# The first stage of a hybrid trunk kernel turned inside out: rows kept, weights passing by, fp32r passes

### What does this kernel compute?

```python
h = rms_norm(x, norm_mix_w)                       # x: 1024 tokens x 1024
proj = h @ w_in                                   # w_in: 1024 x 2728
q_a, k_a, v_a, z_a, a_a, b_a, c_q, c_kv, k_r = split(proj)   # 512 x4, 4, 4, 384, 256, 32
qkv = silu(causal_conv(concat[q_a, k_a, v_a], conv_w))       # 4 taps along the tokens
q, k = l2_norm(q) * 128**-0.5, l2_norm(k)         # per head of 128 channels, 4 heads
o_a = rms_norm(chunk_gated_delta_rule(q, k, v, g(a_a), sigmoid(b_a))) * silu(z_a)
o_b = mla(rms_norm(c_q) @ w_uq, rms_norm(c_kv) @ w_ukv, rope(k_r), ...)
x = x + concat[o_a, o_b] @ w_out
x = x + moe_ffn(rms_norm(x, norm_ffn_w))          # top 4 of 32 experts
out = rms_norm(x, norm_final_w)
```

### What was edited?

`project` now keeps the turned rows of all 1024 tokens, split into `hT_hi` and `hT_lo` (fp32r). The weights come in 48 units of 128 rows of w_in and at most 512 columns, are multiplied by the norm's gain and split by ScalarE (high) and VectorE (low), and share two pairs of buffers that later groups overwrite. Every float32 product becomes three fp32r passes. The order is: for each of eight token tiles the a, b, c_q, c_kv and k_r columns; then for each of 12 heads of q, k and v its 128 channels for 1024 tokens in two banks of 512, with convolution, silu, turning back and store by head; then z by token tile. Scratch tiles lie in the output buffers of mix, and the constants are loaded again at the end. Counters that nobody waits for share one semaphore.

```diff
@@ -198,292 +198,476 @@
-        w_in = sb("w_in_sb", [P, KD, D_IN])
-        hT = [sb(f"hT{u}", [P, KD, P]) for u in range(2)]
-        pQKV = [own.enter_context(nc.psum_tensor(f"pQKV{n}", [P, 4, P], F32)) for n in range(3)]
+        hT_hi, hT_lo = (sb(f"hT_{n}", [P, KD, SEQ], F32R) for n in ("hi", "lo"))
+        wide = [sb(f"w_wide_{n}", [P, KD, D_IN - A0], F32R) for n in ("hi", "lo")]
+        narrow = [sb(f"w_narrow_{n}", [P, KD, GW], F32R) for n in ("hi", "lo")]
...
+        room = m.gdn_o[:].rearrange("p t w -> p (t w)")
+        x_in, h = [room[:, D_MODEL * u:D_MODEL * u + D_MODEL] for u in range(2)], room[:, 2 * D_MODEL:3 * D_MODEL]
+        room = m.attn_o[:].rearrange("p t w -> p (t w)")
+        taps = [room[:, (CONV + SEQ) * u:(CONV + SEQ) * u + CONV - 1 + SEQ] for u in range(2)]
+        conv = [room[:, 2 * (CONV + SEQ):2 * (CONV + SEQ) + SEQ], h]
+        raw = [x[:, GW * n:GW * n + GW] for x in (m.const[:], room) for n in range(4)]
...
+        pQ = [own.enter_context(nc.psum_tensor(f"pQ{n}", [P, 512], F32)) for n in range(2)]
+        pB = [own.enter_context(nc.psum_tensor(f"pB{n}", [P, 4, P], F32)) for n in range(2)]
+        pZ = [own.enter_context(nc.psum_tensor(f"pZ{n}", [P, 512], F32)) for n in range(2)]
...
+        units = [(where, k, at, col, width) for where, at, col, width in (
+            (wide, 0, A0, CKV0 - A0), (wide, CKV0 - A0, CKV0, D_IN - CKV0), (narrow, 0, 0, GW), (wide, 0, GW, GW),
+            (narrow, 0, 2 * GW, GW), (wide, 0, 3 * GW, GW)) for k in range(KD)]
+        UNITS_C, HEADS = 2 * KD, 3 * GH
...
+            def load_next(n):
+                sp.wait_ge(w_split, n - 7 if n < UNITS_C + 4 else n - 3)
+                load_unit(sp, n)
...
+            def store_head(c):
+                if c < 2 * GH:
+                    pool.wait_ge(l2_ms, c + 1)
+                    pool.sem_inc(pool_turn, 1)
+                    pool.tensor_tensor(l2_rs[c % 2][:], l2_ss[c % 2][:], power[:], ALU.pow).then_inc(l2_root, 1)
+                    pool.wait_ge(gout_dve, 2 * c + 2)
+                else:
+                    pool.wait_ge(gout_act, 2 * (c - 2 * GH) + 2)
                 pool.sem_inc(pool_turn, 1)
+                pool.dma_start(m.gdn_in.rearrange("(t p) f -> p t f", p=P)[:, :, c * P:(c + 1) * P], gout[c % 2]).then_inc(stored[c % 2], 16)
...
+            def split(n):
+                k = units[n][1]
+                act.wait_ge(raw_in[n % 8], 16 * (n // 8) + 16)
+                act.activation(unit_at(0, n), raw_at(n), ACT.Copy, scale=norm_w[:, k:k + 1]).then_inc(w_high, 1)
...
+            def take_h(i):
+                for b in range(2):
+                    act.wait_ge(hT_psum, 2 * i + b + 1)
+                    act.copy(hT_hi[:, 4 * b:4 * b + 4, i * P:(i + 1) * P], pT[b][:]).then_inc(hT_high, 1)
...
+            def take_taps(c, half):
+                act.wait_ge(qkv_psum, 2 * c + half + 1)
+                if c >= 2:
+                    act.wait_ge(conv_step, 2 * CONV * (c - 1))
+                at = CONV - 1 + 512 * half
+                act.copy(taps[c % 2][:, at:at + 512], pQ[half][:]).then_inc(taps_ready, 1)
+            def silu(c, half):
+                act.wait_ge(conv_step, 2 * CONV * c + CONV * (half + 1))
+                cols = conv[c % 2][:, 512 * half:512 * half + 512]
+                act.activation(cols, cols, ACT.Silu).then_inc(silu_ready, 1)
+            def take_back(c):
+                for half in range(2):
+                    act.wait_ge(back_psum, 2 * c + half + 1)
+                    if c < 2 * GH:
+                        if half == 0 and c >= 2:
+                            act.wait_ge(l2_root, c - 1)
+                        if half == 0:
+                            act.wait_ge(l2_sq, NT * c)
+                        for t in range(4):
+                            at = P * (4 * half + t)
+                            act.activation(squares[:, at:at + P], pB[half][:, t, :], ACT.Square,
+                                           accum_out=l2_ss[c % 2][:, 4 * half + t:4 * half + t + 1]).then_inc(l2_sq, 1)
+                    else:
+                        if half == 0:
+                            act.wait_ge(stored[c % 2], 16 * (c // 2))
+                        act.copy(gout[c % 2][:, 4 * half:4 * half + 4, :], pB[half][:]).then_inc(gout_act, 1)
...
+            def normalise(i):
+                dve.wait_ge(ss_ready, i + 1)
+                dve.tensor_scalar(ss[i % 2][:], ss[i % 2][:], 1.0 / D_MODEL, EPS, ALU.mult, ALU.add).then_inc(ms_ready, 1)
+                dve.wait_ge(rs_ready, i + 1)
+                dve.wait_ge(hT_psum, 2 * i)
+                dve.tensor_scalar(h, x_in[i % 2], rs[i % 2][:], None, ALU.mult).then_inc(h_ready, 1)
+            def split(n):
+                dve.wait_ge(w_high, n + 1)
+                k = units[n][1]
+                dve.scalar_tensor_tensor(out=unit_at(1, n), in0=raw_at(n), scalar=norm_w[:, k:k + 1], in1=unit_at(0, n).bitcast(F32),
+                                         op0=ALU.mult, op1=ALU.subtract).then_inc(w_split, 1)
+            def take_h(i):
+                for b in range(2):
+                    at = (slice(None), slice(4 * b, 4 * b + 4), slice(i * P, (i + 1) * P))
+                    dve.wait_ge(hT_high, 2 * i + b + 1)
+                    dve.tensor_tensor(hT_lo[at], pT[b][:], hT_hi[at].bitcast(F32), ALU.subtract).then_inc(hT_low, 1)
+            def take_c(i):
+                dve.wait_ge(c_sq, 2 * i + 2)
+                dve.tensor_scalar(c_ss[:, 0:1], c_ss[:, 0:1], 1.0 / Q_LORA, EPS, ALU.mult, ALU.add)
+                dve.tensor_scalar(c_ss[:, 1:2], c_ss[:, 1:2], 1.0 / KV_LORA, EPS, ALU.mult, ALU.add).then_inc(c_ms, 1)
+                dve.tensor_copy(m.ab[:, i:i + 1, :], pZ[i % 2][:, 0:2 * GH].unsqueeze(1))
+                dve.tensor_copy(m.k_rope[:, i:i + 1, :], pQ[i % 2][:, KV_LORA:KV_LORA + ROPE].unsqueeze(1))
+                dve.wait_ge(c_root, i + 1)
+                dve.wait_ge(cT_psum, i)
+                dve.tensor_scalar(cn[:, 0:Q_LORA], pZ[i % 2][:, CQ0 - A0:CKV0 - A0], c_rs[:, 0:1], None, ALU.mult)
+                dve.tensor_scalar(cn[:, Q_LORA:], pQ[i % 2][:, 0:KV_LORA], c_rs[:, 1:2], None, ALU.mult).then_inc(cn_ready, 1)
+            def take_cT(i):
+                cols = slice(i * P, (i + 1) * P)
+                dve.wait_ge(cT_psum, i + 1)
+                dve.tensor_tensor(m.cqT[:, :, cols], pB[0][:, 0:KQ, :], over_width(qn_w[:], P), ALU.mult)
+                dve.tensor_tensor(m.ckvT[:, :, cols], pB[1][:, 0:KKV, :], over_width(kvn_w[:], P), ALU.mult).then_inc(cT_done, 1)
+            def convolve(c, half):
+                dve.wait_ge(taps_ready, 2 * c + half + 1)
+                if c >= 2:
+                    dve.wait_ge(back_psum, 2 * (c - 2) + half + 1)
+                out = conv[c % 2][:, 512 * half:512 * half + 512]
+                for tap in range(CONV - 1, -1, -1):
+                    src = taps[c % 2][:, 512 * half + tap:512 * half + tap + 512]
+                    if tap == CONV - 1:
+                        done = dve.tensor_scalar(out, src, conv_w[:, c, tap:tap + 1], None, ALU.mult)
+                    else:
+                        done = dve.scalar_tensor_tensor(out=out, in0=src, scalar=conv_w[:, c, tap:tap + 1], in1=out,
+                                                        op0=ALU.mult, op1=ALU.add)
+                    done.then_inc(conv_step, 1)
+                    dve.wait_ge(conv_step, 2 * CONV * c + CONV * half + CONV - tap)
...
+            def mean_back(c):
+                dve.wait_ge(l2_sq, NT * (c + 1))
+                dve.tensor_scalar(l2_ss[c % 2][:], l2_ss[c % 2][:], EPS, None, ALU.add).then_inc(l2_ms, 1)
+            def take_back(c):
+                dve.wait_ge(l2_root, c + 1)
+                if c >= 2:
+                    dve.wait_ge(stored[c % 2], 16 * (c // 2))
                 for half in range(2):
+                    dve.scalar_tensor_tensor(out=gout[c % 2][:, 4 * half:4 * half + 4, :], in0=pB[half][:],
+                                             scalar=GDK ** -0.5 if c < GH else 1.0,
+                                             in1=over_width(l2_rs[c % 2][:, 4 * half:4 * half + 4], P),
+                                             op0=ALU.mult, op1=ALU.mult).then_inc(gout_dve, 1)
...
+            for i in range(NT):
+                if i >= 1:
+                    take_c(i - 1)
+                if i + 1 < NT:
+                    take_h(i + 1)
+                if i + 2 < NT:
+                    normalise(i + 2)
+                if i >= 2:
+                    take_cT(i - 2)
+                if i >= 4:
+                    split(UNITS_C + 2 * (i - 4))
+                    split(UNITS_C + 2 * (i - 4) + 1)
+            take_c(NT - 1)
+            take_cT(NT - 2)
+            dve.wait_ge(zeroed, 3)
+            for c in range(HEADS):
+                if c >= 1:
+                    convolve(c - 1, 1)
+                if c == 1:
+                    take_cT(NT - 1)
+                if 2 <= c < 2 * GH + 2:
```

(263 more changed lines are left out.)

150 lines of the change are left out of this document (48 added, 102 removed).

### Where does the old version spend its time?

One profiled execution on the slowest core, in us unless ns is written; L12 is line 12 of the kernel. 1 busy time (PEld: TensorE's weight loads), 2 busy tenths in 40 slices (PEclk: granted clock), 3 DMA queues, 4 the chain that ended last, 5 costly groups with the idle time before them and its releaser, 6 DMA issues. The chain is left out here.

```text
span 2905.7 us, 41910 instructions
## 1 busy us (share of the span) xinstructions
PE 2612.6 (90%) x13662; PEld 2091.3 (72%) x13662; DVE 1873.4 (64%) x2604; ACT 1312.7 (45%) x1653; POOL 339.5 (12%) x269
## 2 busy tenths in 40 slices
PE   6999958888888796899999999999999999999993
PEld 4877857777777453677877877777787777778772
DVE  2444455555555445777687777778777777776884
ACT  1122223232233220566556556556655655665563
POOL 0000011111111212010101001001100100101010
PEclk9999989999999897899999999999999999999997
DMA  5110020000000321887787688778868877876876
GB/s 198 44 43 25 18 73 15 14 14 14 14 14 4 124 72 63 302 290 260 243 295 273 225 283 280 252 264 287 273 219 292 267 259 267 278 262 228 301 250 247
DMA packets 229510, 519.20 MB, mean 179 GB/s; under 512 B 28912, under 2 KB 29040, under 8 KB 228448
## 3 DMA queue, kind: packets, MB, share of 16 engines
q1 hardware_dynamic: 209808, 465.55, 45.3%
q0 software_dynamic: 14464, 42.00, 5.9%
q10 hardware_dynamic: 5200, 11.17, 1.0%
HBM read 485.56 MB, written 43.32 MB: 182 GB/s over the span
## 5 line engine op out<-in xcount | busy, mean ns | idle before, releaser
L2194 DVE TENSOR_TENSOR w_lo<-raw,w_hi 128x2048 fp32r<-128x2048 f32 x400 | 904.3, 2289 | 231.6 <-ACT w_hi L2070 231.5
L2070 ACT CAST w_hi<-raw 128x2048 fp32r<-128x2048 f32 x400 | 747.6, 1905 | 41.5 <-DMA raw<-in_w 33.4
L1909 PE MATMUL eH<-w_hi,x_hi 128*128 128x512 f32 x1056 | 420.2, 398 | 0.0
L1910 PE MATMUL eH<-w_lo,x_hi 128*128 128x512 f32 x1056 | 419.9, 398 | 0.0
L1911 PE MATMUL eH<-w_hi,x_lo 128*128 128x512 f32 x1056 | 415.3, 393 | 0.0
L1909 PEld LDWEIGHTS eH<-w_hi,x_hi 128*128 128x128 f32 x1056 | 198.7, 188 | 48.0
L1911 PEld LDWEIGHTS eH<-w_hi,x_lo 128*128 128x128 f32 x1056 | 198.5, 188 | 48.0
L1910 PEld LDWEIGHTS eH<-w_lo,x_hi 128*128 128x128 f32 x1056 | 198.8, 188 | 45.2
L1909 PE MATMUL eY<-w_hi,act_hi 128*128 128x512 f32 x528 | 222.2, 421 | 4.4 <-DVE act_lo L2255 4.0
L1873 POOL DMA_INDIRECT y<-act_y,main_places x33 | 52.7, 1596 | 1428.4 <-ACT act_y L2152 790.6
L1911 PE MATMUL eY<-w_hi,act_lo 128*128 128x512 f32 x528 | 211.9, 401 | 0.0
(11 more groups left out here) (388 smaller groups left out, 4128.4 us busy)
## 6 DMA issues: line engine op xcount, KB each, us to landing
raw<-in_w SPq DMA_DIRECT2D x402, 1024.0 KB, 6.8
w_in_sb<-in_w_in ACTq DMA_DIRECT2D x4, 2048.0 KB, 15.0
gdn_in<-gout POOLq DMA_DIRECT2D x8, 1024.0 KB, 4.2
x_in<-in_x SPq DMA_DIRECT2D x8, 512.0 KB, 3.4
w_out_sb<-in_w_out SPq DMA_DIRECT2D x2, 2048.0 KB, 10.5
x<-in_x SPq DMA_DIRECT2D x8, 512.0 KB, 4.0
h_rows<-h SPq DMA_DIRECT2D x8, 512.0 KB, 2.6
y<-x SPq DMA_DIRECT2D x8, 512.0 KB, 3.5
```

The source lines that it names most:

```text
L1909: pe.matmul(out, hi, w_hi[s][:, at:at + 512], start=start, stop=False)
L1910: pe.matmul(out, hi, w_lo[s][:, at:at + 512], start=False, stop=False)
L2070: hi_act.mark(act.copy(w_hi[u % SPLIT][:], raw[u % RAW][:]), f"u{u}")
L2194: lo_dve.mark(dve.tensor_tensor(w_lo[u % SPLIT][:], raw[u % RAW][:], w_hi[u % SPLIT][:].bitcast(F32), ALU.subtract), f"u{u}")
```

### How long did it take before?

| | us |
|---|---|
| median of three runs (2909.49 to 2912.55) | 2912.23 |
| the profiled execution | 2907.59 |
| its span | 2905.7 |
| first matmul of `project` at about | 28 |
| first instructions of the next stage, mix | 373.8 |
| TensorE busy in the span | 2612.6 (90%) |
| VectorE busy in the span | 1873.4 (64%) |
| mean granted TensorE clock | 0.966 |

### Faster or slower?

Faster: a run takes 2.9% less time than it did.

| | us |
|---|---|
| after, median of 4 runs (2822.83 to 2828.08) | 2827.14 |
| before, median of 4 runs beside them (2908.68 to 2912.55) | 2910.86 |
| ratio, 95% interval | 0.971 [0.9693, 0.9727] |
| profiled execution after; its span | 2828.08; 2826.2 |
| mix starts at, before and after | 373.79; 285.93 |

The kernel became 83.7 us faster, inside the predicted range and 10 us more than the predicted 74. The stage `project` became 87.9 us shorter.

The account below looks back on a forecast made before the run. The prediction took the first stage to be bound by TensorE and summed 72 (products) + 8 (start) + 6 (end) - 12 (new waits) = 74 us saved, so 2838 us, with a range of 2822 to 2862.

Parts of the forecast that it names:

- The products: First stage on TensorE: the four product groups, 309.6 us before, take 238 us as fp32r passes, 72 us less.
- The start: Start of the first stage: small weight units let first products start at about 12 us; 8 us gained despite splitting 16 units.
- The end: End of the first stage: last store is a 256 KB piece of z, not a tile's normalise, root and store; 6 us.
- The new wait: First pass over the tiles: turning c_q back waits for VectorE's previous evacuation, about 2 us in six tiles, 12 us lost.
- The strongest risk: Head phase: engines lock into a 19 us chain per head, not 12; 84 us lost, about 2922 us; slower overall 0.03.
- the stages behind: Stages after the first: they do not change, so what the first stage saves is saved in the end.

### Why was the prediction right, and which of its terms were off?

**The main cause: three fp32r passes of 512 columns are cheaper than one float32 product.** The prediction said that the first stage is bound by TensorE and took the gain from the price of the products, and this held. With float32 products put back into the new order, and nothing else, the kernel took 2879.5 us in place of 2827.1: the passes are worth 52 us of the 84. In the trace a pass of 512 columns starts every 0.23 us, so three take 0.68 to 0.70 us, against two float32 records of 0.434 us, 0.87 us, in the new order, or four 128-column products of 0.227 us (174.5 us for 768), 0.91 us, in the old. The Trainium skill, "FP8 and Floating Point Precision", section "TensorE Precision Notes", counts four passes through the array for a true float32 product; the ratio here, 0.87 to 0.23, is 3.8, and agrees.

**The width of a pass is what makes them cheap, and the new order gives it.** With the passes for q, k and v cut to 128 columns, as in the old tiles, the kernel took 2949.0 us in its one run, slower than before the change. A pass of 128 columns starts every 0.11 us and not every 0.058 us, a quarter of 0.23, while a float32 product does fall with its width, from 0.87 us to 0.227. Each pass brings a load of 128 weight columns, and these loads were busy for 377 of TensorE's 387 us, so they probably set the pace; that it is they, and not another fixed cost of a pass, was not shown. The Trainium skill, "TensorE: Matmul & The Clock Gate", section "LDWEIGHTS (loading the stationary operand)", puts a load at its columns over 1.2 GHz, 107 ns for 128; the distance measured here, 0.11 us, agrees, though a load's record in the trace is 0.19 us long and lies over the next.

**The products: 72 us forecast, 65 to 68 measured.** The forecast priced all four groups at 238 us (its 134 and 45 us go by 0.2325 us a pass; 0.23 would give 132.5 and 44.2); they measured 244.9, of 309.6 before. The first ten passes started every 0.33 us in place of 0.18 for 392 columns, which is 1.7 us of the gap. Part of the rest is how it is counted: the groups' busy times lie over those of the turning by up to 10.6 us (272.3 of sum for 261.6 of work), and TensorE's work as a whole fell by 67.9 us.

**The start: 8 us forecast, 14.6 measured.** The forecast saw that ScalarE's issuing of the large loads held the first rows back, but charged the splitting of 16 weight units against the gain. They hardly showed: TensorE began to turn the first rows at 12.06 us and the first product started at 15.40 us, after a wait of 1.4 us for the low part of those rows. With the loads moved off ScalarE's queue in the old kernel, together with the waits ahead of them, and nothing else, the first product started at 14.46 us and the kernel took 2894.5 us, 16.9 less than before: the start is the second part of the gain, and does not depend on the new arithmetic.

**The end: 6 us forecast, 9.1 measured.** From the last product to mix it takes 6.05 us in place of 15.13: one silu ahead of the last store, 1.2 us, in place of turning back, squares, root and scaling, 9.9 us. The forecast counted the smaller store too, 256 KB in place of a megabyte; that hardly matters, as mix begins 4.8 us after its issue and began 5.2 us after.

**The new wait: 12 us forecast, 4.8 measured.** The forecast expected about 2 us in six tiles in which turning c_q waits for VectorE's last evacuation. It named the right wait and over-sized it: it came in four tiles, at most 1.2 us each. With that evacuation moved ahead, the wait was gone and the stage ended 4.7 us earlier, in one run. The forecast also put the old kernel's own idle time between first and last product at nothing: it was 3.7 us, 2.1 of them waits for the same kind of evacuation, and is gone. So the idle time in that stretch rose by 1.1 us, not by 12.

**The strongest risk did not come.** Convolution, silu, squares, root and scaling did not lock into one chain: TensorE has no gap from 120 to 240 us, and in the first 80 of these VectorE is busy for 55.1 and ScalarE for 36.4 us.

**One thing the sum left out: the stages behind.** It took them as unchanged. Their code is, but for one thing: counters that nobody waits for, one for each engine before, share one semaphore now. In the profiled pair they took 8.4 us more: 2905.7 - 373.79 = 2531.9 us before, 2826.2 - 285.93 = 2540.3 after. In the four other kernels it was 2538.4 (float32 products), 2536.4 (old arithmetic, moved loads), 2535.5 (128 columns) and 2537.3 (moved evacuation). The old arithmetic with moved loads has half of the difference too, which so cannot come from the new stage's arithmetic. Of the 8.4 us, 5.6 lie in mix (582.3 us from its first load to the next stage's, then 587.9), 2.9 in route (202.3, then 205.2), and none in experts and finish (1747.3, then 1747.2). Route took 202.3 and 202.5 us in the two kernels with separate counters and 204.1 to 206.7 in the four with the shared one. So its part may come with the change, by the shared counter or by something else that these four have in common; no run separates them. Mix's part is another matter: 587.3 us with the old arithmetic and moved loads, 584.0 to 587.9 in the four. In mix it goes with TensorE's clock after the pause between the stages, which is at 1.2 GHz (a granted clock of 0.50) in all six when mix begins. These are windows of 4 us that begin 16 us after mix's start, and of 10 us that begin 40 us after it, for before and then after:

```profile
389.79:393.79 4.00, 4.00 (x32) 4.00 (x32) 0.00 (x1) 0.48 (x1) 1.03 (x1) 0.84 0.01 2
...
413.79:423.79 10.00, 9.19 (x68) 7.73 (x67) 4.10 (x7) 3.31 (x7) 2.99 (x3) 1.00 0.01 2
```

```profile
301.93:305.93 4.00, 4.00 (x22) 4.00 (x21) 0.00 (x0) 0.48 (x1) 1.03 (x1) 0.54 0.00 0
...
325.93:335.93 10.00, 8.21 (x40) 6.88 (x41) 3.53 (x5) 1.95 (x4) 4.53 (x4) 0.66 0.00 0
```

After, the clock rose later, and fell once more, to a mean of 0.66 in the second window, where the kernel before stayed at 1.00. The first tile of mix took 3.1 us longer, 85.3 in place of 82.2. In the four other kernels the same window and tile were 0.68 and 85.6 us (moved loads), 0.66 and 85.2 (moved evacuation), 0.83 and 83.0 (float32 products), 1.00 and 82.2 (128 columns): the tile is longer where the clock fell. The Trainium skill, "TensorE: Matmul & The Clock Gate", section "What's actually happening", says that the gate's watch runs free of the kernel's start, so the point at which the clock rises varies; the six traces, with 0.54 to 0.84 in the first of the two windows, are in line with that. The rest stays open, with the part in route. The profiled pair also overstates the loss: its execution before was 3.3 us under the median, that after 0.9 us over its own. If the stage itself took the same in every execution, which was not measured, the loss by the medians is 87.9 - 83.7 = 4.2 us.

The terms as measured: 64.2 us between first and last product (65.3 of work, less 1.1 of idle time), 14.6 at the start and 9.1 at the end are the 87.9 us of the stage; less 8.4 behind it, 79.5 us in the profiled pair and 83.7 in the medians. The forecast came within 10 us partly by luck. The gain in the products and the cost of the new wait were both put too high, so that their errors nearly cancelled: 60 us forecast for the two together, 64.2 measured. And of the 9.7 us by which start and end were put too low, the stages behind, which the sum had at nothing, took back 4.2 in the medians.

### What carries over to other kernels?

Before splitting a float32 product into three fp32r passes, take the columns that a pass moves from the tiling: at 512 columns three passes took 0.69 us against 0.87 for float32, at 128 columns 0.33 against 0.227. If the tiling moves few columns, turn it around first, so that the long dimension is the moving one. And look at which engine issues the first large loads: where its own first work feeds everyone, the loads belong on another queue, which, with the waits ahead of them gone too, gave 16.9 us here.

### What did the runs show of the hardware that was not expected?

- A pass of 128 columns starts every 0.11 us in fp32r and a float32 record of 128 columns took 0.114 us (174.5 us for 1536 records before): at that width the number type makes next to no difference to one record, and float32 needs two where the split needs three. A float32 product costs 3.8 passes at 512 columns, but 2.0 at 128.
- Five loads of w_in keep the issuing queue busy for 14.93 us on ScalarE and 17.25 us on SyncE.
- The stages behind, whose code differs only in the shared counter, took between 2531.9 and 2540.3 us in six kernels, which goes in part with TensorE's clock in the first tile of mix: 82.2 to 83.0 us where it stayed above 0.8, 85.2 to 85.6 where a window of 10 us had 0.66 to 0.68.
